# Zeroed rounded products, forwards and backwards, ahead of a decoder trunk's projections

**Trace summary.** The page is one execution under the profiler, slowest core; times in us unless marked ns, Lnnn a source line. Parts: engine busy times, 40 slices in busy tenths (PEclk is TensorE's granted clock), DMA queues, the critical chain, the costliest instruction groups (busy, mean ns, idle before and its releaser), DMA issues.

```text
span 2544.0 us, 51052 instructions
## 1 busy us (share of the span) xinstructions
PE 2530.7 (99%) x19426; PEld 2503.1 (98%) x19426; DVE 1475.7 (58%) x2011; ACT 1016.2 (40%) x1412; POOL 330.8 (13%) x279
## 2 busy tenths in 40 slices
PE   9999999999999999999999999999999999999998
PEld 9999999999999999999999999999999999999998
DVE  6678787555554445555545787775555444555544
ACT  5454554333333333333334545443333333333333
POOL 3011003111110011111100200131111000111111
PEclk9999999999999999999999999999999999999999
DMA  6545445454455444454455554454444554544553
GB/s 233 173 159 182 158 143 170 157 165 165 165 171 168 157 165 165 165 165 166 165 166 166 177 174 153 142 166 166 165 165 165 165 168 163 165 165 165 166 166 136
DMA packets 116516, 420.84 MB, mean 165 GB/s; under 512 B 13840, under 2 KB 15120, under 8 KB 116368
## 3 DMA queue, kind: packets, MB, share of 16 engines
q1 hardware_dynamic: 109296, 397.72, 47.2%
q0 software_dynamic: 4112, 14.78, 1.8%
q10 hardware_dynamic: 3024, 7.16, 0.9%
HBM read 411.06 MB, written 11.87 MB: 166 GB/s over the span
## 4 chain that ended last, share of the span: by engine, by line
PE 97%; DVE 1%; ACT 1%; issue 0%; DVEq 0%; POOL 0%; POOLq 0%
PE gp L1601 31%; PE gp L1605 31%; PE gp L1603 31%; PE mb L1654 1%; PE mb L1765 0%; PE mb L1778 0%; PE mb L1847 0%; PE mb L1786 0%; PE mb L1663 0%; ACT sc L564 0%; PE mb L1712 0%; PE mb L1729 0%; ACT sc L562 0%; DVE wlo L767 0%; PE mb L1840 0%
## 5 line engine op out<-in xcount | busy, mean ns | idle before, releaser
L767 DVE TENSOR_TENSOR wlo<-raw,whi 128x1024 fp32r<-128x1024 f32 x754 | 987.0, 1343 | 362.7 <-ACT whi L427 359.3
L427 ACT ACTIVATE whi<-raw 128x1024 fp32r<-128x1024 f32 x754 | 768.7, 1051 | 583.6 <-PE gp L1605 549.5
L1601 PE MATMUL gp<-xh,whi 128*128 128x288 f32 x4096 | 885.7, 297 | 0.0
L1605 PE MATMUL gp<-xl,whi 128*128 128x288 f32 x4096 | 877.0, 295 | 0.0
L1603 PE MATMUL gp<-xh,wlo 128*128 128x288 f32 x4096 | 875.0, 295 | 0.0
L1601 PEld LDWEIGHTS gp<-xh,whi 128*128 128x128 f32 x4096 | 656.5, 188 | 7.7 <-issue 5.9
L1603 PEld LDWEIGHTS gp<-xh,wlo 128*128 128x128 f32 x4096 | 659.2, 188 | 0.0
L1605 PEld LDWEIGHTS gp<-xl,whi 128*128 128x128 f32 x4096 | 655.7, 188 | 0.0
L1605 PE MATMUL gp<-fl,whi 128*128 128x288 f32 x1408 | 303.2, 296 | 0.0
L1603 PE MATMUL gp<-fh,wlo 128*128 128x288 f32 x1408 | 301.1, 295 | 0.0
L1601 PE MATMUL gp<-fh,whi 128*128 128x288 f32 x1408 | 301.0, 294 | 0.0
(11 more groups left out here) (266 smaller groups left out, 1656.2 us busy)
## 6 DMA issues: line engine op xcount, KB each, us to landing
raw<-wstream SPq DMA_DIRECT2D x754, 512.0 KB, 4.3
s<-s_cache POOLq DMA_DIRECT2D x8, 512.0 KB, 10.6
hs_out<-s ACTq DMA_DIRECT2D x8, 512.0 KB, 3.3
caches_out<-caches POOLq DMA_DIRECT2D x8, 496.0 KB, 8.7
x<-x_in ACTq DMA_DIRECT2D x4, 576.0 KB, 8.6
kct<-kt_cache POOLq DMA_DIRECT2D x4, 512.0 KB, 6.1
vct<-v_cache POOLq DMA_DIRECT2D x4, 512.0 KB, 6.8
y_out<-x SPq DMA_DIRECT2D x3, 576.0 KB, 2.9
```

The costliest lines, as they stand in the source:

```text
L427: a.activation(whi[slot][:], raw[slot][:], ACT.Copy).then_inc(hi_ready, 1)
L767: v.tensor_tensor(wlo[slot][:], raw[slot][:], whi[slot][:].bitcast(F32), ALU.subtract).then_inc(lo_ready, 1)
L1601: t.matmul(outs[c], whi[slot][:, k, c * P:(c + 1) * P], mv_hi, start=first, stop=False)
L1605: mm = t.matmul(outs[c], whi[slot][:, k, c * P:(c + 1) * P], mv_lo, start=False, stop=end)
```

**Starting point.**

| | before |
|---|---|
| median of 2 runs | 2545.51 us |
| the profiled execution, its own time | 2545.56 us |
| its span in the profile | 2544.0 us |
| granted TensorE clock, mean | 0.999 |
| PE (TensorE products) busy | 2530.7 us, 99% of the span |
| DVE (VectorE) busy | 1475.7 us, 58% |
| ACT (ScalarE) busy | 1016.2 us, 40% |
| POOL (GpSimd) busy | 330.8 us, 13% |
| share of the chain that ended last on PE | 97% |

**Computes.**

```python
for l in range(DEPTH):                       # DEPTH = 2
    h = rms_norm(x, norm_mix[l])
    proj = h @ w_in[l]                       # 2048 x 5120
    q, k, v, hq, hf, hi, hg, cb, cc, ch = jnp.split(proj, split_idx, axis=-1)
    ...                                      # attention a, HGRN2 o, short convolution yc
    x = x + jnp.concatenate([a, o, cb * yc], axis=-1) @ w_out[l]
    h = rms_norm(x, norm_ffn[l])
    gate, up = jnp.split(h @ w_gate_up[l], 2, axis=-1)     # 2048 x 11264
    x = x + (jax.nn.silu(gate) * up) @ w_down[l]           # 5632 x 2048
y = rms_norm(x, norm_final)
```

**Patch.** It sets aside two buffers of zeros in `wide`, one for weights (512 elements) and one for moving operands (4096), filled by two more memsets on GpSimd. All waits for `ones_set` go from 5 to 7. Between the warm-up and the first group TensorE runs 17 series: each is a float32 product of 128 columns into `mb[1]` and then 14 or 24 rounded products of 288 columns into `mb[0]`. The eleven series of 14 keep one weight and one moving address, 0 to 224 bytes past the buffer's start, backwards. The six series of 24 change weights and moving addresses by the slab's steps, three forwards and three backwards. Backwards (`turned`) means that the moving operand and the output start at their last column and step by -1. Nothing reads the results.

```diff
+        warm = [wide[0] + (-wide[0]) % 512, wide[1]]
+        zero_w = sub(warm, "zero_w", [P, 512], F32R)
+        warm[0] = warm[0] + (-warm[0]) % 512
+        zero_m = sub(warm, "zero_m", [P, 4096], F32R)
...
-            a.wait_ge(ones_set, 5)
+            a.wait_ge(ones_set, 7)
...
-                v.wait_ge(ones_set, 5)
+                v.wait_ge(ones_set, 7)
...
             e.memset(qz[:], 0.0).then_inc(ones_set, 1)
+            e.memset(zero_w[:].bitcast(F32), 0.0).then_inc(ones_set, 1)
+            e.memset(zero_m[:].bitcast(F32), 0.0).then_inc(ones_set, 1)
...
-            t.wait_ge(ones_set, 5)
+            t.wait_ge(ones_set, 7)
             for _ in range(AWAKE):
                 t.matmul(mb[0][:, 0:P], mean_x[:], mean_x[:], start=True, stop=True)
+            def series(pairs, turned=False):
+
+                t.matmul(mb[1][:, 0:P], mean_x[:], mean_x[:], start=True, stop=True)
+                for i, (w_at, m_at) in enumerate(pairs):
+                    m, out = zero_m[:, m_at // 4:m_at // 4 + TOK], mb[0][:, 0:TOK]
+                    if turned:
+                        m = bass.AP(m.tensor, m.offset + TOK - 1, [m.ap[0], (-1, TOK)])
+                        out = bass.AP(out.tensor, out.offset + TOK - 1, [out.ap[0], (-1, TOK)])
+                    t.matmul(out, zero_w[:, w_at // 4:w_at // 4 + P], m, start=(i == 0), stop=(i == len(pairs) - 1))
+
+            for m_at in (0, 16, 32, 48, 64, 96, 112, 128, 160, 192, 224):
+                series([(0, m_at)] * 14, True)
+            for at_ in (48, 80, 112):
+                series([(640 * (k % 2) + 512 * (j in (2, 3)), 1152 * k + 4096 * 2 * (j > 3) + at_) for k in range(4) for j in range(6)])
+            for at_ in (0, 48, 112):
+                series([(640 * (k % 2) + 512 * (j in (2, 3)), 1152 * k + 4096 * 2 * (j > 3) + at_) for k in range(4) for j in range(6)], True)
```

**Predicted.** The prediction took TensorE to bound the kernel and summed 3.9 us of memset wait, 39.6 us of rounded products and 5 us of float32 products to 48.5 us: 2,545.5 + 48.5 = 2,594.0 us, range 2,588 to 2,622 us.

**Effect.** Run time went up by 1.8%.

| | before | after |
|---|---|---|
| median of 2 runs | 2545.51 us | 2591.27 us (2591.03 to 2591.50) |
| ratio, with its 95% interval | | 1.018 [1.0136, 1.0223] |
| span in the profile | 2544.0 us | 2589.9 us |

The kernel became 45.8 us slower, 1.8%. The interval, from two runs of each, reaches over 2%; but the slower of the two runs after, 2591.50 us, is 1.81% above the fastest of all 44 runs of the kernel before that were made here, 2545.39 us. The first rows are from the page after: busy times and the granted clock.

What follows compares the result with a forecast made beforehand.

Steps and rivals of the forecast that it cites:

- under 2% as the likeliest case: Whole kernel: within 2% of the time before, chance 0.58; slower by over 2% 0.41, faster by over 2% 0.01.
- the 2% line: Whole kernel: 2,596.4 us, the time at 2% slower; the forecast of 2,594.0 us, 1.9% more, was called close to it.
- Work ahead of the projections appears almost in full: TensorE's queue before the projections: added work shows in the time almost in full, with too little idle time later.
- The memsets hold the warm-up back by 3.9 us: Start of warm-up: two more GpSimd memsets, about 0.5 and 3.5 us, some 3.9 us until the first product may start.
- 298 rounded products at 133 ns, 39.6 us: The 17 series: 298 rounded products of 288 columns at 133 ns each, as in the projections, make 39.6 us.
- Address distance and direction leave that rate alone: Rounded products of the series: address distance and running backwards leave the 133 ns each unchanged.
- a halved rate backwards: Rival, the 226 turned products: a backward operand or output halves the rate, another 30 us, 2,624 us; no separate chance given.
- 17 float32 products at 0.3 us, 5 us: The 17 series: float32 products of 128 columns, about 0.3 us each against 0.36 at most in the warm-up, so 5 us.
- The warm-up itself stays as long as it was: Warm-up of 23 products, 8.29 us in the prediction: no change of its length entered the sum.

**Why the prediction was right, and which terms were off.**

**The outcome and its main cause.** The change made the kernel 45.8 us slower, 2591.27 against 2545.51 us, because TensorE is the bound from its first product to the end (busy 2530.7 of 2544.0 us before) and the additions stand in its queue ahead of all other work. The 298 rounded products of 288 columns cause most of it: run with nothing else in the series they fill 39.47 us. The 17 float32 products add 3.7 us, and the wait for the memsets of the zeros 3.9 us; with the warm-up freed from that wait alone the kernel took 2587.48 us, 3.8 less. With the memsets and waits but no series it took 2548.71 us.

**The forecast** was 2594 us within 2588 to 2622 us, under 2% as the likeliest case. The mechanism and the side of the 2% line were right; the time was 2.7 us too high.

- *Work ahead of the projections appears almost in full, as nothing later can win it back.* Right. The first projection started 46.43 us later and the span grew by 45.9 us; 0.53 us came back, 0.46 us of it in the first 14 us of the projections, where small delays vanished.
- *The memsets hold the warm-up back by 3.9 us.* Right: 5.66 against 1.74 us, memsets of 0.53 and 3.52 us. The rate had been worked out from two shorter memsets of the trace before.
- *298 rounded products at 133 ns, 39.6 us.* Right: 39.47 us, 132.4 ns each.
- *Address distance and direction leave that rate alone; a halved rate backwards would cost 30 us and give 2624 us.* The first half held, the second did not happen. With all products forwards the kernel took 2591.43 us against 2591.27 us, and the series took 43.27 against 43.19 us. Among the eleven distances the starts of the series lie 2.05 to 2.09 us apart.
- *17 float32 products at 0.3 us, 5 us.* This term was mis-sized: 0.22 us each, 3.7 us. The 0.36 us from which it was estimated is a mean over a warm-up of two paces, and the quicker one was there to be read in the trace of the kernel before.
- *The warm-up itself stays as long as it was* (said by adding nothing for it). It took 7.37 instead of 8.05 us in the two profiles, but that needs no effect of the change. The moment at which the pace rises differs between executions, also with the same start, and in all seven profiles with 23 products the warm-up lasts 6.84 to 8.05 us. That is 0.7 us of luck in this comparison.

The two paces stand in the kernel before, in two stretches of its warm-up; each row has the start of the first instruction and the time to the end of the last:

```profile
2.12 5.54 PE L1847 MATMUL mb<-mean_x 128*128 128x128 f32 x25
...
7.86 2.17 PE L1847 MATMUL mb<-mean_x 128*128 128x128 f32 x18
```

Less the last instruction's own 0.42 and 0.27 us these are 5.12 us for 24 distances and 1.90 us for 17: 0.213 and 0.112 us. With two instructions to a product the later pace gives 0.22 us.

The errors were 1.3 us in the float32 term, 0.7 us in the warm-up, 0.5 us of small delays and 0.1 us in the rounded products: 2.6 of the 2.7 us.

**What the sum left out.** The kernel before has two levels of its own, 2545.4 to 2545.9 us and 2547.0 to 2547.6 us. In a profile of the upper one VectorE runs 0.3 us late, after a later transfer of weights, and TensorE waits 0.60 us for it at 13 us. At 18 us VectorE's steps that make the low parts of the activations meet GpSimd's additions: two of them take 1.7 instead of 0.5 us each, and TensorE waits another 1.41 us. In the lower level the same steps take 0.52 us and the addition 2.26 instead of 1.45 us. Both runs ahead of the change's result were of the lower level, so the difference came out near the full price. In the changed kernel the same slow steps happen (3.27 us for the last two) and nobody waits, since TensorE is in the series until 56 us; measured from the upper level the change costs 44 us.

**What to carry to other kernels.**

Where one engine is busy throughout, work put ahead on its queue can be priced by start-to-start distances of the same shape, product by product, and it comes out within a microsecond in forty. Take such distances from a stretch at the settled pace, never from a mean that holds the first microseconds, and not from the number of instructions in a window, which includes those that were already running. Before crediting a change with one or two microseconds, run the kernel before often enough to see its levels, and give each wait only to the instructions that need it: here that was worth 3.8 us.

**What the runs showed of the hardware.**

- A moving operand and an output with step -1 run at the forward rate: 226 float32r products of 288 columns, all of zeros, within 0.08 us in all.
- Start addresses of the moving operand 0 to 224 bytes on change a series of 14 products (2.07 us) by at most 0.04 us.
- A float32r product of 128 x 128 by 288 columns costs 132.4 ns in an unbroken stream; a float32 one of 128 columns between them costs 0.22 us.
- The instructions of float32 products of 128 columns, two to a product, start 0.213 us apart at first and 0.112 us apart from 3.4 to 5.9 us after the first on, at different moments in executions that began alike, with the granted clock given as 1.00 throughout.
- Where a VectorE `scalar_tensor_tensor` with two SBUF inputs met a GpSimd addition that reads SBUF, one of the two was held up: the VectorE step took 1.70 instead of 0.52 us beside additions of 1.45 us, or the addition took 2.26 us beside steps of 0.52 us.
